# An attention unit's value products moved into the next step of a merged recurrence-and-attention stage

## What was changed

The value products of a unit, and the copy that keeps their result, are no longer the last thing of the step that turns the unit's map. On both engines they stand in the step after it: on TensorE behind that step's joining products or its solve for u (in an early step behind its scores), on ScalarE behind the copy of those products. The last unit's stand after the loop. VectorE's program is the same.

```diff
+    steps = list(zip(plan, [None] + [last for _, _, _, last in plan]))
...
-            for n, p, a, last in plan:
+            for (n, p, a, last), before in steps:
                 if n < 0 and a is not None:
                     scores(a)
                 if n >= 0:
...
                         join(n, p)
                     else:
                         solve_u(n)
+                if before is not None:
+                    multiply(before)
                 t = chunk_at(n, p, "cumulate", 2, 2)
...
                 if last is not None and groups_of(last) == 2:
                     turn_map(last, 1)
-                if last is not None:
-                    multiply(last)
+            if plan[-1][3] is not None:
+                multiply(plan[-1][3])
             state_w(NC - 1)
...
-            for n, p, a, last in plan:
+            for (n, p, a, last), before in steps:
                 if n >= 0:
                     if p < NLV:
                         keep_M(n, p)
                     else:
                         keep_u(n)
+                if before is not None:
+                    keep_out(before)
                 if n >= 1 and p == 1:
                     keep_o(n - 1)
...
                     exps(a, 1)
-                if last is not None:
-                    keep_out(last)
+            if plan[-1][3] is not None:
+                keep_out(plan[-1][3])
             keep_o(NC - 1)
```

## The computation

```python
# gated delta rule, by chunks: a is lower triangular
sol = triangular_solve(a, concatenate([v*beta, k*beta*exp(gcum)]))
u, w = sol[..., :DV], sol[..., DV:]
v_new = u_i - w_i @ S
o_i = (q_i * exp(g_i)) @ S + (q_i @ k_i.T * d_i) @ v_new
S = S * exp(g_last) + (k_i * exp(g_last - g_i)).T @ v_new
...
# differential attention, causal, 128 queries at a time
p = softmax(q @ k.T * scale)           # two maps per head
amap = p[:, :, 0] - lam * p[:, :, 1]
o = amap @ v                           # the value products
```

## The kernel as it stood

| | before |
|---|---|
| median of 3 runs, us | 1698.4 |
| profiled execution: time / span, us | 1701.65 / 1700.1 |
| TensorE busy over the span | 93% |
| VectorE busy over the span | 58% |
| ScalarE busy over the span | 31% |
| value products (L1458) in the stage: busy, us (count) | 43.0 (288) |
| turning of maps (L1450): first start, last start, us | 444.2, 703.0 |

### One profiled run, no edit

How to read it: one execution, slowest core, us unless ns; L and a number is a source line. 1 busy time by engine, 2 the same in 40 slices (tenths; PEclk the granted TensorE clock), 3 DMA queues, 4 the chain that set the end, 5 groups by cost and what they waited for, 6 DMA issues and landing times.

```text
span 1700.1 us, 29171 instructions
## 1 busy us (share of the span) xinstructions
PE 1577.8 (93%) x11283; PEld 1494.5 (88%) x11283; DVE 994.3 (58%) x1460; ACT 522.0 (31%) x820; POOL 308.6 (18%) x698
## 2 busy tenths in 40 slices
PE   5999999999688888787899999999999999999998
PEld 5899999899567776543899999999999999999997
DVE  3454459888466676455545555556465555565654
ACT  4244333332344444352322312212222131221214
POOL 3200036564344243142000000000000000000000
PEclk9899999999799999889899999999999999999999
DMA  4221111221311411184512201111021020120104
GB/s 148 114 63 43 44 42 38 74 78 65 90 36 25 121 30 37 50 311 126 176 43 69 69 26 62 41 45 58 16 62 59 28 62 12 62 62 25 49 0 112
DMA packets 146842, 113.59 MB, mean 67 GB/s; under 512 B 21547, under 2 KB 134717, under 8 KB 145078
## 3 DMA queue, kind: packets, MB, share of 16 engines
q1 hardware_dynamic: 141746, 102.66, 20.3%
q0 software_dynamic: 1664, 6.29, 0.9%
q10 hardware_dynamic: 3350, 3.53, 0.6%
HBM read 90.59 MB, written 21.74 MB: 66 GB/s over the span
## 4 chain that ended last, share of the span: by engine, by line
PE 51%; DVE 1%; ACT 1%; issue 0%; ACTq 0%
PE f_up L3022 29%; PE f_down L3029 14%; PE f_up L185 5%; PE f_up L2982 1%; PE f_up L3009 1%; PE f_up L3029 0%; PE f_up L3067 0%; DVE h_rstd L2862 0%; DVE o_lo L2842 0%; PE f_up L3056 0%; PE f_down L2972 0%; ACT f_tail_tok L2790 0%; DVE dn_lo L2953 0%; PE f_down L3003 0%; DVE w_lo L2811 0%
## 5 line engine op out<-in xcount | busy, mean ns | idle before, releaser
L3022 PE MATMUL f_up<-h_hi,w_hi 128*128 128x352 f32 x1032 | 335.1, 325 | 1.9 <-DVE w_lo L2811 1.2
L3022 PE MATMUL f_up<-h_hi,w_lo 128*128 128x352 f32 x1032 | 333.4, 323 | 0.0
L3022 PE MATMUL f_up<-h_lo,w_hi 128*128 128x352 f32 x1032 | 333.4, 323 | 0.0
L185 PE MATMUL proj<-x_hi,win_hi 128*128 128x352 f32 x672 | 222.3, 331 | 5.3 <-issue 3.0
L185 PE MATMUL proj<-x_hi,win_lo 128*128 128x352 f32 x672 | 219.3, 326 | 0.0
L185 PE MATMUL proj<-x_lo,win_hi 128*128 128x352 f32 x672 | 219.2, 326 | 0.0
L3022 PEld LDWEIGHTS f_up<-h_hi,w_hi 128*128 128x128 f32 x1032 | 193.8, 188 | 2.5 <-DVE w_lo L2811 1.5
L3022 PEld LDWEIGHTS f_up<-h_hi,w_lo 128*128 128x128 f32 x1032 | 194.0, 188 | 0.0
L3022 PEld LDWEIGHTS f_up<-h_lo,w_hi 128*128 128x128 f32 x1032 | 193.7, 188 | 0.0
L2912 DVE TENSOR_TENSOR feat<-f_down,feat 128x352 f32<-128x352 f32 x256 | 127.3, 520 | 65.3 <-PE f_down L3029 65.3
L3029 PE MATMUL f_down<-f_g_hi,dn_hi 128*128 128x352 f32 x512 | 165.4, 323 | 0.0
(11 more groups left out here) (453 smaller groups left out, 2813.9 us busy)
## 6 DMA issues: line engine op xcount, KB each, us to landing
w_raw<-in_w_up SPq DMA_DIRECT2D x44, 512.0 KB, 3.9
win_raw<-in_w_in SPq DMA_DIRECT2D x28, 512.0 KB, 4.1
dn_raw<-in_w_down SPq DMA_DIRECT2D x11, 1024.0 KB, 5.2
p_key<-in_cache_k SPq DMA_DIRECT2D x32, 256.0 KB, 3.5
x_scratch<-feat SPq DMA_DIRECT2D x1, 4224.0 KB, 13.4
feat<-x_scratch SPq DMA_DIRECT2D x8, 528.0 KB, 8.5
feat<-in_x_prompt SPq DMA_DIRECT2D x8, 512.0 KB, 8.3
c_DD<-dd_scratch SPq DMA_DIRECT2D x8, 512.0 KB, 4.0
```

Source lines behind the costliest of these rows:

```text
L185: mm = nc.tensor.matmul(out, w[:, k, :], x[:, k, g * TG:(g + 1) * TG], start=(k == 0 and i == 0), stop=(k == KT - 1 and i == 2))
L3022: mm = nc.tensor.matmul(up[u % RING][:, 0:TG], a[s][:, kk, :], b, start=(kk + x == 0), stop=(kk == KT - 1 and x == 2))
```

## A guess before measuring

No single engine bounds the merged stage; TensorE, the busiest, idles in short waits. A gain of 8 us less a loss of 4, part ending in VectorE's waits, gave about 3 us faster: 1695 us, 8 times in 10 between 1687 and 1703.

## Timing with the edit

About level: a run takes 0.37% more time than it did.

| | before | after |
|---|---|---|
| median of 15 runs each, us | 1696.06 | 1701.12 |
| lowest to highest, us | 1690.29 to 1701.74 | 1697.67 to 1707.05 |
| ratio, 95% interval | | 1.0037 (1.0021 to 1.0054) |
| profiled execution: span, us | 1700.1 | 1700.4 |
| turning of maps: first start, last start, us | 444.2, 703.0 | 437.4, 702.9 |

The account below looks back on a forecast made before the run.

Parts of the forecast that it names:

- a loss of 4 us: Some 8 steps whose join or solve waits for VectorE or decays: the old order used the wait, 0.3 to 0.9 us lost.
- a gain of 8 us: Some 15 other steps, early ones included: joining or solving products fill the value products' wait for the map, 0.4 to 0.7 us.
- The mechanism: Solve in the sampled chunk: decays come after value products had begun; solve starts about 590.85, later products end 0.9 us later.
- the size at level 1: Level-1 join: its products, 0.44 us, can fill part of the value products' wait of 1.21 us.
- The way to the other side: Joins or solves that wait: value products behind them delay extending products, 0.8 us in 16 steps, 1711 us; over 0.5% slower: 0.07.

## Review

### Why the prediction was wrong

**What was forecast.** A gain of 3 us by way of two terms, a loss of 4 us where the first products wait themselves and a gain of 8 us elsewhere. Measured was a loss of 0.37%, about 6.3 us (3.6 to 9.2 by the interval). The time itself, 1701.12 us, lies inside the range of 1687 to 1703, but the direction was wrong. That it lies inside is luck: the range was built on a median of 1698.4 us for the kernel before, which came out at 1696.06 beside the changed one; 0.37% on top of 1698.4 would have been 1704.7 us.

**The main cause.** The value products of a unit stood ahead of the solve for u and filled the time in which VectorE and ScalarE make the decays that the solve's PSUM bank waits for. Put behind the solve they are shut out: TensorE runs its matmuls in order, waits for the decays with ready products behind it, and runs these afterwards. In the changed kernel the solve waits 10.8 us in six places, against 1.5 us in one before. With the products put behind the solve in chunks 0 to 5 alone, the kernel was 0.42% slower (0.20 to 0.63%); with the change made everywhere but at the solve, 0.23% faster (0.48% faster to 0.03% slower). With that order in chunks 0 to 5 and the solve moved to a free bank, so that nothing ahead of the products waits for the decays, the kernel was 0.15% faster (0.34% faster to 0.03% slower). The clock does not explain the difference that the wait makes in chunks 0 to 5: with it and without it the stage ran at a mean granted clock of 0.93, TensorE busy for 216.5 and 215.7 us, but idle for 49.7 us with the wait and for 40.6 without. In the old order it was idle for 45.0 us with the old bank and 41.6 with the free one, so the new order costs idle time only where the solve waits.

**What was right.** The mechanism was seen in advance, in the sampled chunk: that the solve needs decays which come after the map's last copy, and that the new order does not use that wait. Right too was the size at level 1 in chunks 1 to 3: there the time between the first state product and the read-out of the state, which holds the level-1 join, fell by 0.46 to 0.50 us in undisturbed steps (at the full clock; for chunk 1 in the kernel with TensorE's half of the change alone).

**The step that failed: the gain of 8 us in some 15 other steps.** It counted the waits of the value products that are filled as time won, 0.4 to 0.7 us for each step. The waits did vanish, 14.3 us to 2.9, but with the change everywhere except at the solve the measured gain was 0.23%, 3.9 us, in an interval from 0.5 us slower to 8.2 us faster. The undisturbed steps show how little is behind it. At level 1 chunks 4 to 7 won only 0.08 to 0.26 us each, so that level 1 gave about 2 us in all. At level 0, by the kernel with the change everywhere but at the solve, chunks 4 to 6 won 0.25 to 0.52 us and chunks 0 and 2 nothing, 1.2 us together. At level 2 the wait only changed its owner: the joining products stood 9.4 us idle for VectorE instead of 5.6. The level-2 steps of chunks 2 and 5 grew, from 7.21 to 7.78 and from 8.66 to 9.55 us, those of chunks 1, 4 and 6 changed by 0.12, -0.09 and -0.20 us: 1.3 us lost. With the order changed at level 2 alone the time stayed where it was (ratio 0.9993, 0.9973 to 1.0014). So levels 0 and 1 won 3.2 us instead of 8, and level 2 took 1.3 of them back. In the early steps no gain could be told from the clock: up to the first join they took 40.2 us before and 40.7 after, at a mean granted clock of 0.79 and 0.75.

**A second term was too small: the loss of 0.3 to 0.9 us in some 8 steps, 4 us.** At the solve alone it is 0.67 to 1.12 us in the undisturbed steps of chunks 0, 2 and 4 (13.50 to 14.17 us and 14.94 to 16.06); with 1.09, 0.34 and 0.91 us in chunks 1, 3 and 5 the six solves make 5.3 us. The kernel with this place alone took 6.5 us more than the kernel before, 0.40% (0.21 to 0.58%). The forecast measured the loss in one chunk and treated it as one place among many; it is in every chunk that still has decays ahead, six times.

**The way to the other side that the prediction named** was of this kind, products shut out behind a join or solve that waits, but at 16 steps of 0.8 us beyond the gains, 13 us. The solves that came to wait were six, and the loss about half of that.

**Rivals that fell.** ScalarE now waits 31.5 us for the value products instead of 20.4, but with ScalarE's half undone the kernel was still 0.47% slower (0.21 to 0.73%). With the products behind the solves of chunks 6 and 7 alone, which wait for no decays, the time did not change (ratio 1.0004, 0.9988 to 1.0021).

**What stays open.** With the free bank and the products behind all eight solves, the kernel took 1701.71 us, against 1695.46 with the free bank and the old order; the ratios to the kernel before are 1.0022 (0.9994 to 1.0049) and 0.9989 (0.9959 to 1.0018). With chunks 6 and 7 left out it took 1695.85 us. Whether the place itself costs there is not shown: in the one trace of that kernel, 1701.66 us long, the merged stage was short (257.4 us, TensorE idle for 40.9) and the time behind it long (1002 us against 996 to 998 in the ten other traces), where the program is the same. A part of what chunks 6 and 7 cost may also be the clock, as told below. The steps at full clock account for some 3.4 of the 6.3 us, 5.3 lost at the solves and 1.9 won elsewhere; the rest may be the lower clock of some stretches, but how much of the whole change's loss that is was not separated.

### What to carry to other kernels

Before an instruction is moved ahead of another on an engine that runs in order, ask of both when they are ready: the one that is ready later belongs behind, for it holds up whatever follows it. A shrinking wait in the profile is no gain until the time between two points outside the reordered pair shrinks. If the order is wanted all the same, take away the reason for the wait first, here a PSUM bank that another engine still reads.

### What the hardware showed that was not expected

Where the new order made one long wait of two short ones, the clock fell. In chunk 6 the solve waits for nothing, so the new order runs through and leaves TensorE one long wait for VectorE's map. The timeline of the kernel with the products behind the solves of chunks 6 and 7, and its granted clock there in stretches of 2 us (busy times; the third number from the end is the clock as a share of full speed):

```profile
664.78 1.06 PE L1386 MATMUL c_chain<-c_vb,c_DD 128*128 128x128 f32 x8
665.67 0.61 PE L1460 MATMUL a_turned<-a_mapT,a_v 128*128 128x128 f32 x4
666.12 1.06 PE L1391 MATMUL c_chain<-c_DD,c_kbg 128*128 128x128 f32 x8
669.72 0.66 PE L1452 MATMUL a_turned<-ident,a_e 128*128 128x128 f32 x4 [2.55 <-DVE a_e L1709]
...
672.26 2.93 PE L1460 MATMUL a_turned<-a_mapT,a_v 128*128 128x128 f32 x12 [0.46 <-ACT a_mapT L1549]
```

```profile
668.00:670.00 2.00, 0.28 (x3) 0.28 (x4) 1.56 (x3) 0.26 (x2) 0.00 (x0) 1.00 0.09 25
670.00:672.00 2.00, 1.79 (x10) 1.09 (x8) 0.76 (x2) 1.24 (x3) 0.00 (x0) 0.57 0.00 0
672.00:674.00 2.00, 1.74 (x8) 1.75 (x9) 0.53 (x1) 0.20 (x1) 0.00 (x0) 0.50 0.00 0
```

The kernel with the products behind the solves of chunks 0 to 5 alone has the old order here:

```profile
677.90 0.71 PE L1460 MATMUL a_turned<-a_mapT,a_v 128*128 128x128 f32 x4 [0.52 <-ACT a_mapT L1549]
678.45 1.06 PE L1386 MATMUL c_chain<-c_vb,c_DD 128*128 128x128 f32 x8
...
682.15 0.65 PE L1452 MATMUL a_turned<-ident,a_e 128*128 128x128 f32 x4 [1.76 <-DVE a_e L1709]
...
684.44 1.60 PE L1460 MATMUL a_turned<-a_mapT,a_v 128*128 128x128 f32 x12 [0.46 <-ACT a_mapT L1549]
```

Two waits, 0.52 and 1.76 us, became one of 2.55; behind it the clock stands at 0.50 of full speed (1.2 of 2.4 GHz), and twelve value products take 2.93 us instead of 1.60. All five traces with the products behind the solve in chunk 6 show a lower clock there, none of the six others does. A long wait is not needed, though: in the same trace the clock also fell between 564 and 566 us (0.61), after waits of no more than 0.88 us, and in the trace of before it fell to 0.52 between 585 and 587 us, after a wait of 1.76 us like the one that leaves it at 1.00 here. The Trainium skill says in "TensorE: Matmul & The Clock Gate", section "What's actually happening", that the gate follows how busy the engine has been; these rows agree in direction. The step became 1.76 us longer (13.94 against 12.18), too little to show in the kernel's time.

A single trace can mislead by as much as the change is worth. In the profiled execution of before, one scaling of a map on VectorE (128x1024) took 2.34 us, against about 0.75 for the two others of that size (two more of the eleven traces have such a one, 2.23 and 2.27 us), and the clock stood at half from 643 to 650 us. So its chunk 5 took 16.28 us where other traces with the old order at the solve took as little as 11.65; beside it the trace after, with 12.55 us, seemed to win 3.7 us there.
